# Weaving the compression and gate units into the first eight attention maps of a float32 transformer pair

## The chip, the cores and the metric

One NeuronCore of a Trainium2 (trn2) chip runs the whole program. The metric is the device time of one execution in microseconds (us); the number given is the median of the runs. Engines are called as the profile calls them: PE (TensorE), PEld (its weight loads), DVE (VectorE), ACT (ScalarE), POOL (GpSimd) and SP (SyncE, which only issues transfers here).

## The reference

Two transformer blocks on 512 tokens of width 1024, batch 1, all in float32. The first block has a sliding-window attention with sinks (8 heads), a sparse attention of three branches (compressed, selected, window; 8 heads), sigmoid gates, a feed-forward part with a causal convolution. The second has MLA, differential and memory attention. What the change touches, cut from the reference:

```python
def first_block(x, ...):
    h = rmsnorm(x, norm_mix[l])
    proj = h @ w_in[l]
    (qa, ka, va, qb, kc, vc, ksl, vsl, kw, vw, g_nsa, g_a, g_b) = jnp.split(proj, IN_OFFSETS, axis=-1)
    y_a = swa_sink_attention(heads(qa), heads(ka), heads(va), attn_sinks[l], table_a)   # softmax over [logits, sink]
    k_cmp = compress(heads(kc), cmp_pos_k[l], cmp_w1_k[l], cmp_w2_k[l])
    v_cmp = compress(heads(vc), cmp_pos_v[l], cmp_w1_v[l], cmp_w2_v[l])
    y_b = nsa_attention(heads(qb), k_cmp, v_cmp, ...)
    merged = sigmoid(g_a) * (y_a @ w_up_a[l]) + sigmoid(g_b) * (y_b @ w_up_b[l])

def compress(kv, pos, w1, w2):      # blocks of 32 tokens, stride 16
    blocks = kv[:, idx] + pos
    return gelu(blocks @ w1) @ w2
```

The inputs are those of a seeded generator; the second block also needs cosines and sines of the token positions (rope).

## The kernel before

Every float32 operand of a product is split into a high part (fp32r) and a low part (what the high part leaves over), and each product is three matmuls, high by high, high by low, low by high (`three`, L1424 to L1426).

**Units.** The weights come from device memory as a stream of units of 128x1024, one after the other, in two buffers each. A unit `c` goes through four hands: SP loads it to `RAW` (when the low part of unit c-2 is made), ACT copies the high part to `WHI` (`stream`, L485, when unit c-2 has been used by PE), POOL subtracts and writes `WLO` (L471), PE multiplies. `unit_used` counts the units that PE is done with. A gate unit (`gate_a`, "ga") is a full product of 24 matmuls of 128x512 into one PSUM bank; DVE then scales it into `X` (L982) and ACT takes its sigmoid (L592). A compression unit ("cmp") is 12 matmuls of 128x256; four of them make the keys' hidden layer, four the values', both in bank 2. The table `GC` sets their order: 13 units, five gates and eight compressions, between the value projection and the attention. The other three gates are `GA_FILL`, put into attention steps -1, 1 and 3.

**Attention.** `attention("ab")` runs over 24 maps: maps 0 to 7 are the window heads with sinks, maps 8 to 23 the sparse ones. Each engine has its own loop, in which step `i` handles several maps at different stages:
- PE, step i: `scores` of map i+2 (12 matmuls for a sink map), a filler unit, `turn` of map i (transposes of the probabilities, L1569), `values` of map i-1 (12 matmuls);
- DVE, step i: `biased` of map i+1 (bias and maximum, L1052), `normed` of map i (L1061 adds the sink, L1062 reciprocal, L1087 scales the probabilities in place, in SBUF), then the evacuation of a gate if there was one, then the low parts of the turned map i-1 (L943), then the low part of the output of map i-2;
- ACT, step i: the high parts of the turned map i-1 (L636), the exponentials of map i+1 (L653), in maps with sinks each preceded by a 128x1 exponential of the sink (L644, four a map), then the `stream` of a filler, then the high part of the output of map i-2 (L675).

Every engine takes its instructions strictly in this order; a wait at one holds all behind it. Before the maps ACT also computes the sines (L606, L607), whose arguments DVE prepares (17 small operations from L1001 to L1018) among the 13 units, and the gelu of the compressed hidden layer (L608), which PE turns at step 0 and multiplies at step 2 (`compressed`). At step 8 ACT takes the sigmoids of gates 5, 6 and 7. After the maps comes `merge`: four rounds of two gate units (g_b) and one output unit each.

## Time and profile before

| | us |
|---|---|
| median of 3 runs | 1278.14 (1277.75 to 1278.21) |
| the profiled execution, its own time | 1277.79 |
| its span, first to last instruction | 1276.0 |
| PE busy | 1144.6 (90%) |
| DVE busy | 677.4 (53%) |
| ACT busy | 556.5 (44%) |
| POOL busy | 388.1 (30%) |
| mean granted TensorE clock | 0.925 |

The page is of one execution. Times in the trace count from the start of the span. The compression and gate units run from about 118 to 177 us of the span, the eight sink maps from there to about 246 us. Matmuls are pipelined: a row's duration is longer than the distance to the next row, so what a group of matmuls costs is read from the starts of rows.

### The profile page before, as it was taken

To read this page: it belongs to the slowest core of one execution; us is meant where nothing else is said; L and a number is where in the kernel's file an instruction comes from. 1 tells how busy PE (TensorE), PEld (TensorE's weight loads), DVE (VectorE), ACT (ScalarE), POOL (GpSimd) and SP (SyncE) were. 2 spreads that over 40 slices of the span, in tenths; PEclk is the share of its full clock that TensorE was granted. 3 is DMA by queue.
4 is the path that set the end of the run, shared out by engine and by line. 5 is a ranking of instruction groups with operands and counts; after the bars stand their busy time and mean duration, and the time that the engine had idled before them with its cause. 6 is when DMAs were issued, how large, how long until landed. Compare 5 with 4: busy or idle time off the path is not lost.

```text
span 1276.0 us, 15992 instructions
## 1 busy us (share of the span) xinstructions
PE 1144.6 (90%) x5378; PEld 954.3 (75%) x5378; DVE 677.4 (53%) x1486; ACT 556.5 (44%) x1139; POOL 388.1 (30%) x170
## 2 busy tenths in 40 slices
PE   6999789999999999999999999998988886656888
PEld 3788668887787877888888888886866775555777
DVE  4427427766754466444454432142777376677851
ACT  5224256755543334444444434243334355534631
POOL 2235542000014443444444445344442300000013
PEclk9999798799999999999999999998998966866999
DMA  5453331101113332222222243222221200000003
GB/s 182 101 171 109 121 104 50 38 17 34 34 34 104 127 104 95 83 99 99 99 97 88 95 134 113 83 99 99 99 83 59 90 1 1 1 33 17 1 17 115
DMA packets 34451, 99.81 MB, mean 78 GB/s; under 512 B 5675, under 2 KB 7851, under 8 KB 34219
## 3 DMA queue, kind: packets, MB, share of 16 engines
q1 hardware_dynamic: 24444, 84.45, 19.8%
q10 hardware_dynamic: 9952, 14.64, 3.8%
q8 instruction: 33, 0.54, 0.2%
q14 instruction: 22, 0.18, 0.1%
HBM read 96.84 MB, written 5.61 MB: 80 GB/s over the span
## 4 chain that ended last, share of the span: by engine, by line
issue 61%; POOL 14%; PE 13%; DVE 7%; ACT 2%; DMA 1%; POOLq 1%; ACTq 0%; DVEq 0%
POOL WLO L471 14%; PE PS L1424 4%; PE PS L1426 3%; PE PS L1425 3%; DVE BLO L943 1%; PE PS L1569 1%; DVE PB L1052 1%; PE PS L1724 1%; DVE PB L1087 1%; DMA X<-xT 1%; DVE PB L1160 1%; ACT PB L653 1%; POOLq L467 0%; DVE BLO L1337 0%; DVE HLO L1337 0%
## 5 line engine op out<-in xcount | busy, mean ns | idle before, releaser
L471 POOL TENSOR_TENSOR WLO<-RAW,WHI 128x1024 fp32r<-128x1024 f32 x158 | 385.7, 2442 | 876.5 <-ACT WHI L485 876.3
L485 ACT ACTIVATE WHI<-RAW 128x1024 fp32r<-128x1024 f32 x160 | 169.0, 1057 | 376.0 <-PE PS L1426 348.7
L1424 PE MATMUL PS<-HHI,WHI 128*128 128x512 f32 x648 | 260.9, 403 | 23.4 <-POOL WLO L471 12.8
L1425 PE MATMUL PS<-HLO,WHI 128*128 128x512 f32 x648 | 257.5, 397 | 0.0
L1426 PE MATMUL PS<-HHI,WLO 128*128 128x512 f32 x648 | 257.0, 397 | 0.0
L1424 PEld LDWEIGHTS PS<-HHI,WHI 128*128 128x128 f32 x648 | 125.2, 193 | 54.7 <-issue 15.0
L1424 PE MATMUL PS<-BHI,WHI 128*128 128x512 f32 x368 | 146.1, 397 | 2.5 <-DVE BLO L943 1.3
L1425 PEld LDWEIGHTS PS<-HLO,WHI 128*128 128x128 f32 x648 | 125.0, 193 | 26.2 <-issue 0.8
L1426 PEld LDWEIGHTS PS<-HHI,WLO 128*128 128x128 f32 x648 | 124.7, 192 | 26.4
L1425 PE MATMUL PS<-BLO,WHI 128*128 128x512 f32 x368 | 144.4, 392 | 0.0
L1426 PE MATMUL PS<-BHI,WLO 128*128 128x512 f32 x368 | 144.3, 392 | 0.0
L1424 PE MATMUL PS<-BHI 128*128 128x256 f32 (+10 forms) x316 | 111.3, 353 | 22.4 <-ACT PB L653 9.7
L943 DVE TENSOR_TENSOR BLO<-PS,BHI 128x256 fp32r<-128x256 f32 (+4 forms) x196 | 90.3, 512 | 45.9 <-ACT BHI L549 14.7
L1425 PE MATMUL PS<-BLO,BHI 128*128 128x256 f32 (+10 forms) x316 | 104.6, 331 | 0.0
L905 DVE TENSOR_TENSOR PS<-PS,PB 128x512 f32<-128x512 f32 x63 | 43.9, 697 | 114.2 <-PE PS L1426 112.9
L1426 PE MATMUL PS<-BHI,BLO 128*128 128x256 f32 (+10 forms) x316 | 104.4, 331 | 0.0
L653 ACT ACTIVATE PB<-PB,ST 128x256 f32<-128x256 f32 (+2 forms) x192 | 95.6, 500 | 16.5 <-DVE ST L1052 14.4
L1424 PEld LDWEIGHTS PS<-BHI 128*128 128x128 f32 (+2 forms) x316 | 66.2, 210 | 31.9 <-ACT PB L653 10.2
L1424 PEld LDWEIGHTS PS<-BHI,WHI 128*128 128x128 f32 x368 | 69.8, 190 | 21.1 <-issue 4.1
L1569 PE MATMUL PS<-IDN,PB 128*128 128x128 f32 x368 | 63.8, 312 | 24.3 <-DVE BLO L943 17.1
L636 ACT ACTIVATE BHI<-PS 128x256 fp32r<-128x256 f32 (+3 forms) x144 | 50.9, 420 | 74.0 <-PE PS L1564 42.8
L1426 PEld LDWEIGHTS PS<-BHI,WLO 128*128 128x128 f32 x368 | 69.7, 189 | 14.9
(234 smaller groups left out, 1665.0 us busy)
## 6 DMA issues: line engine op xcount, KB each, us to landing
RAW<-wstream SPq DMA_DIRECT2D x160, 512.0 KB, 3.2
X<-xT ACTq DMA_DIRECT2D x4, 512.0 KB, 9.9
bias_b<-bias_rows ACTq DMA_DIRECT2D x2, 1024.0 KB
FX<-bias_b ACTq DMA_DIRECT2D x8, 256.0 KB, 2.6
X<-xT ACTq DMA_DIRECT2D x8, 256.0 KB, 3.4
outT<-X ACTq DMA_DIRECT2D x8, 256.0 KB, 2.5
bias_a<-bias_rows ACTq DMA_DIRECT2D x1, 1024.0 KB
FX<-bias_a ACTq DMA_DIRECT2D x8, 128.0 KB, 2.5
```

Source lines behind the costliest of these rows:

```text
L471: pool.tensor_tensor(WLO[:, s, :], RAW[:, s, :], WHI[:, s, :].bitcast(F), ALU.subtract).then_inc(split_lo, 1)
L485: act.activation(WHI[:, c % 2, :], RAW[:, c % 2, :], ACT.Copy).then_inc(split_hi, 1)
L636: ins = act.activation(*turned_aps(m, pt, q, 0), ACT.Copy)
L653: ins = act.activation(dst, src, ACT.Exp, bias=stat(m, NMAX)[:, q:q + 1], scale=sc, accum_out=stat(m, SUM)[:, q:q + 1])
L905: dve.tensor_tensor(PS[:, bank, :], PS[:, bank, :], RSTD, ALU.mult).then_inc(scaled, 1)
L943: return dve.tensor_tensor(dst_lo, src, dst_hi.bitcast(F), ALU.subtract)
L1052: ins = dve.tensor_tensor_reduce(prob_of(m, q), PS[:, b, o:o + nk], bias_of(m, q), -m["scale"], init, ALU.add, ALU.min, stat(m, NMAX)[:, q ...
L1087: ins = dve.tensor_scalar(ap, ap, w, None, ALU.mult)
L1424: pe.matmul(dst, a[0], b[0], start=first, stop=False, **kw)
L1425: pe.matmul(dst, a[0], b[1], start=False, stop=False, **kw)
L1426: return pe.matmul(dst, a[1], b[0], start=False, stop=last, **kw)
L1569: ins = pe.transpose(PS[:, 3 + b, o + j * P:o + (j + 1) * P], pr[:, p0:p0 + P], IDN[:, :])
```

## The change

The gate and compression units are now 16 in one table. Four (`AHEAD`) stand before the attention; the other 12 stand at steps -1 to 6, one before the `turn` of the step (`PRE`) and, at steps -1 to 2, one after it (`POST`). The sigmoids of all eight gates are taken at ACT's step 8. The sines and their arguments move to `merge`: DVE's 17 operations to round 0, ACT's to round 1, their use to round 2. The gelu moves to ACT's step 3, `compressed` to PE's steps 3 and 4. The exponential of the sink is one instruction of 128x4 for a map, after the map's others, and not four of 128x1; a negated copy of the sinks (`NSINK`) serves the maximum. The blocks of the keys now lie in the tiles that the turned maps 1, 3, 5 use, those of the values in the tiles of maps 2, 4, 6, and map 0 is turned into tile 18 too (`CB`, `turned_slot`), so that ACT's L636 has new waits: for map 0 on compression unit 3, for map 1 on `values` of map 0, for map 2 on compression unit 7. Units 2 to 7 of the gates all go to bank 5, and each waits for the evacuation of the one before.

```diff
-GC = [("ga", 0), ("cmp", 0), ("ga", 1), ("cmp", 1), ("cmp", 2), ("ga", 2), ("cmp", 3), ("cmp", 4),
-      ("ga", 3), ("cmp", 5), ("cmp", 6), ("ga", 4), ("cmp", 7)]
-GA_BANK = [0, 1, 5, 3, 4, 5, 5, 5]
-GA_FILL = {-1: 5, 1: 6, 3: 7}
+AHEAD = [("ga", 0), ("cmp", 0), ("ga", 1), ("cmp", 1)]
+PRE = {-1: ("ga", 2), 0: ("ga", 3), 1: ("cmp", 4), 2: ("cmp", 6), 3: ("ga", 4), 4: ("ga", 5), 5: ("ga", 6), 6: ("ga", 7)}
+POST = {-1: ("cmp", 2), 0: ("cmp", 3), 1: ("cmp", 5), 2: ("cmp", 7)}
+GC = AHEAD + [f[i] for i in range(-1, 7) for f in (PRE, POST) if i in f]
+GA_BANK = [3, 1] + [5] * 6
...
+        CB = (18, 14)
+        def turned_slot(name, m):
+            if name != "ab":
+                return GROUP[name][1][m["n"] % 2]
+            return PT_AB[m["i"] % 2] if m["i"] else 18
...
                         if m["n"] > 2:
                             act.wait_ge(A["pv"], m["n"] - 2)
-                        pt = pts[m["n"] % 2]
+                        if name == "ab" and i - 1 == 0:
+                            used(gc_unit("cmp", 3))
+                        if name == "ab" and i - 1 == 1:
+                            act.wait_ge(A["pv"], 1)
+                        if name == "ab" and i - 1 == 2:
+                            used(gc_unit("cmp", 7))
+                        pt = turned_slot(name, m)
...
+                    if name == "ab" and i - 1 in PRE:
+                        stream(gc_unit(*PRE[i - 1]) + 2)
...
                             for q in qs:
-                                if m.get("sink"):
-                                    act.activation(stat(m, SINK)[:, q:q + 1], row("sinks", 8)[:, m["h"]:m["h"] + 1],
-                                                   ACT.Exp, bias=stat(m, NMAX)[:, q:q + 1], scale=-1.0)
...
+                        if m.get("sink"):
+                            ins = act.activation(stat(m, SINK), stat(m, NMAX), ACT.Exp,
+                                                 bias=row("sinks", 8)[:, m["h"]:m["h"] + 1])
...
+                    if name == "ab" and i - 1 in POST:
+                        stream(gc_unit(*POST[i - 1]) + 2)
+                    if name == "ab" and i == 3:
+                        act.activation(FX[:, 6, :], PS[:, 2, :], ACT.Gelu_apprx_tanh).then_inc(gelu_done, 1)
...
                     if name == "ab" and i == 8:
-                        for n in (5, 6, 7):
+                        for n in range(NH):
                             gate_a(n)
...
+                    if name == "ab" and i in POST:
+                        gc(*POST[i])
+                    if name == "ab" and i in (3, 4):
+                        compressed(i)
```

**PE at map 0.** In the rows, `PS<-IDN,PB` is `turn`, `PS<-WHI,BHI` and its neighbours a compression unit, `PS<-HHI,WLO` the end of a gate unit, `PS<-BHI` `scores`. Before, `scores` of map 3 stand behind the turn of map 0:

```order
L1569 MATMUL PS<-IDN,PB 128x128 [waits ga_done,ab_normed]
L1569 MATMUL PS<-IDN,PB 128x128 x2
L1569 MATMUL PS<-IDN,PB 128x128 [waits ga_done,ab_normed]
L1569 MATMUL PS<-IDN,PB 128x128 x3
L1424 MATMUL PS<-BHI 128x128 [waits ab_biased]
L1425 MATMUL PS<-BLO,BHI 128x128
L1426 MATMUL PS<-BHI,BLO 128x128
```

Now:

```order
L1444 MATMUL PS<-HHI,WLO 128x512
L1595 MATMUL PS<-IDN,PB 128x128 [waits ga_done,ab_normed]
L1595 MATMUL PS<-IDN,PB 128x128 x2
L1595 MATMUL PS<-IDN,PB 128x128 [waits ga_done,ab_normed]
L1595 MATMUL PS<-IDN,PB 128x128 x3
L1442 MATMUL PS<-WHI,BHI 128x256 [waits split_lo,cb_lo]
L1443 MATMUL PS<-WLO,BHI 128x256
L1444 MATMUL PS<-WHI,BLO 128x256
```

The turn now has gate unit 3 ahead of it and compression unit 3 behind it, and with the latter a wait for `split_lo`, POOL's low part.

**ACT at its step 1.** `BHI<-PS` are the high parts of turned map 0, `WHI<-RAW` a unit's high part, `PB,ST<-PB,ST` the exponentials of map 2. Before:

```order
L485 ACTIVATE WHI<-RAW 128x1024 [waits unit_used,raw_loaded0]
L617 ACTIVATE FX<-PS 128x512 [waits gelu_t]
L636 ACTIVATE BHI<-PS 128x128 [waits ab_turned]
L636 ACTIVATE BHI<-PS 128x2x128
L636 ACTIVATE BHI<-PS 128x2x128 [waits ab_turned]
L636 ACTIVATE BHI<-PS 128x2x128
L644 ACTIVATE ST<-RW,ST 128x1 [waits ab_biased]
L653 ACTIVATE PB,ST<-PB,ST 128x128
```

Now:

```order
L638 ACTIVATE BHI<-PS 128x128 [waits ab_turned,unit_used]
L638 ACTIVATE BHI<-PS 128x2x128
L638 ACTIVATE BHI<-PS 128x2x128 [waits ab_turned]
L638 ACTIVATE BHI<-PS 128x2x128
L496 ACTIVATE WHI<-RAW 128x1024 [waits unit_used,raw_loaded1]
L663 ACTIVATE PB,ST<-PB,ST 128x128 [waits ab_biased]
L663 ACTIVATE PB,ST<-PB,ST 128x256
L663 ACTIVATE PB,ST<-PB,ST 128x256 [waits ab_biased]
L663 ACTIVATE PB,ST<-PB,ST 128x256
L666 ACTIVATE ST<-ST,RW 128x4
L577 DMA FX<-bias_a 128x256 [waits ab_biased]
L496 ACTIVATE WHI<-RAW 128x1024 [waits unit_used,raw_loaded0]
```

The copy of map 0 has a second wait, for a used unit, and two units' high parts stand behind it, one before and one behind the exponentials.

## Rows read from the trace of the kernel before

**Rows 1.** Windows: busy us of PE, PEld, DVE, ACT, POOL; then PEclk, DMA share, GB/s:

```profile
139.00:176.00 37.00, 28.45 (x139) 23.84 (x138) 7.34 (x9) 11.08 (x12) 21.29 (x9) 0.91 0.37 118
176.00:226.00 50.00, 46.82 (x280) 39.97 (x280) 32.66 (x125) 36.43 (x122) 11.92 (x5) 0.93 0.24 80
226.00:246.00 20.00, 20.00 (x107) 18.24 (x108) 14.68 (x66) 14.42 (x51) 0.00 (x0) 0.66 0.11 27
```

**Rows 2.** Waits, 118 to 262 us: total, times, longest:

```profile
ACT WHI L485 <- PE PS L1426: 25.0, 8, 8.6
...
ACT WHI L485 <- DMA RAW<-wstream: 15.4, 4, 5.6
...
PE PS L1424 <- POOL WLO L471: 13.5, 7, 4.9
```

**Rows 3.** Timeline of PE: start, us, instruction, idle time before it:

```profile
129.62 0.79 PE L1424 MATMUL PS<-HHI,WHI 128*128 128x512 f32 x1 [4.95 <-POOL WLO L471]
...
141.49 0.48 PE L1424 MATMUL PS<-WHI,BHI 128*128 128x256 f32 x1 [2.32 <-POOL WLO L471]
...
153.88 0.35 PE L1424 MATMUL PS<-WHI,BHI 128*128 128x256 f32 x1 [2.29 <-POOL WLO L471]
...
219.82 1.75 PE L1569 MATMUL PS<-IDN,PB 128*128 128x128 f32 x7 [1.33 <-DVE BLO L943]
```

**Rows 4.** Timeline of ACT and POOL: a unit's high part and its low part:

```profile
190.17 1.05 ACT L485 ACTIVATE WHI<-RAW 128x1024 fp32r<-128x1024 f32 x1
...
191.30 2.38 POOL L471 TENSOR_TENSOR WLO<-RAW,WHI 128x1024 fp32r<-128x1024 f32 x1 [9.32 <-ACT WHI L485]
```

**Rows 5.** Timeline of PE: starts of a compression unit's first and fourth parts, of step 3:

```profile
137.58 0.28 PE L1424 MATMUL PS<-WHI,BHI 128*128 128x256 f32 x1
...
138.66 0.28 PE L1424 MATMUL PS<-WHI,BHI 128*128 128x256 f32 x1
...
207.45 0.32 PE L1424 MATMUL PS<-BHI 64*128 64x128 f32 x1
...
209.04 0.50 PE L1424 MATMUL PS<-HHI,WHI 128*128 128x512 f32 x1
...
214.61 0.93 PE L1569 MATMUL PS<-IDN,PB 128*128 128x128 f32 x7
...
215.29 0.36 PE L1424 MATMUL PS<-BHI 128*128 128x256 f32 x1
...
216.82 0.32 PE L1424 MATMUL PS<-BHI 64*128 64x128 f32 x1
```

**Rows 6.** Timeline of DVE: one rope operation, then two of `normed`:

```profile
132.09 0.20 DVE L1010 TENSOR_SCALAR KR<-COS 128x64 f32<-128x64 f32 x1
...
191.43 2.27 DVE L1061 TENSOR_TENSOR ST<-ST 128x4 f32<-128x4 f32 x1
...
217.47 1.08 DVE L1087 TENSOR_SCALAR PB<-PB,ST 128x128 f32<-128x128 f32 x4
```

**Rows 7.** Groups of ACT, 118 to 262 us: count, then busy us, mean ns:

```profile
L653 ACT ACTIVATE PB<-PB,ST 128x256 f32<-128x256 f32 x28 | 14.0, 501 | 0.3 <-DVE ST L1052 0.3
...
L644 ACT ACTIVATE ST<-RW,ST 128x1 f32<-128x1 f32 x32 | 9.2, 287 | 0.5
```

**Rows 8.** Timeline of ACT at steps 8 to 11:

```profile
241.28 1.17 ACT L636 ACTIVATE BHI<-PS 128x128 fp32r<-128x128 f32 x4 [2.41 <-PE PS L1569]
...
244.76 1.28 ACT L592 ACT_TABLE_LOAD   x1
...
246.06 1.67 ACT L592 ACTIVATE X<-X 128x512 f32<-128x512 f32 x3
...
266.07 0.38 ACT L636 ACTIVATE BHI<-PS 128x256 fp32r<-128x256 f32 x1 [6.06 <-PE PS L1564]
```

**Rows 9.** Timeline of POOL and DVE in round 1 of `merge`:

```profile
402.78 2.39 POOL L471 TENSOR_TENSOR WLO<-RAW,WHI 128x1024 fp32r<-128x1024 f32 x1 [4.81 <-ACT WHI L485]
...
405.25 0.70 DVE L905 TENSOR_TENSOR PS<-PS,PB 128x512 f32<-128x512 f32 x1 [4.13 <-PE PS L1426]
```

More of the change, by code:

```diff
@@ L594, in _ @@
             u = UNIT["gc"]
-            for c in range(13):
+            for c in range(len(AHEAD)):
                 stream(u + c + 2)
@@ L600, in _ @@
                     bias_load(1)
[L601 to L608 removed]
+                for h in (2 * c, 2 * c + 1):
+                    act.dma_start(BCMP[:, h, :], bias_c[h]).then_inc(ld_cmp, 16)
             def attention(name):
@@ L614, in attention @@
                 for i in range(-1, len(maps) + 2):
-                    if name == "ab" and i == 1:
-                        act.wait_ge(gelu_t, 1)
-                        act.activation(FX[:, 7, :], PS[:, 2, :], ACT.Copy).then_inc(gelu_copied, 1)
-                    if name == "ab" and i == 3:
-                        act.wait_ge(cmp_mm, 1)
-                        for g in range(2):
-                            half = slice(64 * g, 64 * g + 64)
-                            ins = act.activation(hi(22)[half, KC:KC + 32], PS[half, 2, 64 * g:64 * g + 32], ACT.Copy)
-                        ins.then_inc(cmp_hi, 1)
                     tile = diff_tile(maps, i - 4)
@@ L637, in attention @@
                             ins.then_inc(A["p_hi"], 1)
+                    if name == "ab" and i - 1 in PRE:
+                        stream(gc_unit(*PRE[i - 1]) + 2)
+                    if name == "ab" and i == 4:
+                        act.wait_ge(gelu_t, 1)
+                        act.activation(FX[:, 7, :], PS[:, 2, :], ACT.Copy).then_inc(gelu_copied, 1)
+                    if name == "ab" and i == 5:
+                        act.wait_ge(cmp_mm, 1)
+                        for g in range(2):
+                            half = slice(64 * g, 64 * g + 64)
+                            ins = act.activation(hi(22)[half, KC:KC + 32], PS[half, 2, 64 * g:64 * g + 32], ACT.Copy)
+                        ins.then_inc(cmp_hi, 1)
                     if i + 1 < len(maps):
@@ L1050, in biased @@
                         (b, o), (_, nk) = m["place"][q], m["spans"][q]
-                        init = row("sinks", 8)[:, m["h"]:m["h"] + 1] if m.get("sink") else 3e38
+                        init = NSINK[:, m["h"]:m["h"] + 1] if m.get("sink") else 3e38
                         ins = dve.tensor_tensor_reduce(prob_of(m, q), PS[:, b, o:o + nk], bias_of(m, q), -m["scale"], init,
@@ L1096, in attention @@
                 for i in range(-1, len(maps) + (2 if name == "ab" else 3)):
-                    if name == "ab" and i == 4:
+                    steps = [(biased, i + 1), (normed, i)]
+                    for f, j in (steps[::-1] if name == "dm" else steps):
+                        if 0 <= j < len(maps):
+                            f(A, maps[j])
+                    if name == "ab" and PRE.get(i - 1, "-")[0] == "ga":
+                        n = PRE[i - 1][1]
+                        gate_a(n, gc_unit("ga", n))
+                    if name == "ab" and i == 5:
                         dve.wait_ge(cmp_hi, 1)
@@ L1104, in attention @@
                         ins.then_inc(cmp_lo, 1)
-                    steps = [(biased, i + 1), (normed, i)]
-                    for f, j in (steps[::-1] if name == "dm" else steps):
-                        if 0 <= j < len(maps):
-                            f(A, maps[j])
-                    if name == "ab" and i - 1 in GA_FILL:
-                        n = GA_FILL[i - 1]
-                        gate_a(n, UNIT["ga"] + n - 5)
                     if name == "ab" and i - 1 in UA_FILL:
@@ L1516, in _, with gc @@
                     ins = three(PS[:, 2, 256 * w:256 * w + 256], [b[:, tp * P:(tp + 1) * P] for b in cbs],
-                                weight(u + c, j, 256, 256), tp == 0, tp == 15)
+                                weight(c, j, 256, 256), tp == 0, tp == 15)
                 ins.then_inc(unit_used, 1)
+            def gc(kind, n):
+                if kind == "ga":
+                    gate_a(n)
+                else:
+                    compress(n)
+            pe.wait_ge(proj_out, 13)
+            for kind, n in AHEAD:
+                gc(kind, n)
+            pe.wait_ge(v_lo, 4)
+            pe.wait_ge(v_hi, 5)
             def compressed(step):
-                if step == 0:
+                if step == 3:
                     pe.wait_ge(gelu_done, 1)
@@ L1559, in turn @@
                     elif "bias" in m:
-                        pe.wait_ge(ga_done, 5 if m.get("sink") else 8)
+                        pe.wait_ge(ga_done, 1 if m.get("sink") else 8)
                     for q in qs:
@@ L1600, in attention @@
                 for i in range(-2, len(maps) + 2):
-                    if name == "ab" and i in (0, 2):
-                        compressed(i)
                     if name == "mla" and i == 0:
```

108 lines of the change are left out of this document (47 added, 61 removed).

## The prediction, made before the changed kernel had run

> **What bounds the kernel now.** I read the windows of the stage first, then the totals of the waits, then the timelines of PE, ACT, POOL and DVE. Over the whole span PE is busy nine tenths of the time, so what can be gained is PE's idle time and its low clock. In the stretch of the units (139 to 176 us) PE is busy 28.45 of 37 us [rows 1]; what ends its waits is POOL's low part, 13.5 us in 7 waits from 118 to 262 us [rows 2]. The reader should see 4.95 us once and then 2.3 us at every second compression unit [rows 3]: a compression unit keeps PE for 4 x 0.36 = 1.45 us (0.36 from starts 137.58 and 138.66, three parts apart) [rows 5], while the next unit for the same buffer takes 0.1 + 1.05 us on ACT and 2.4 us on POOL (190.17 to 193.68) [rows 4]. In the sink maps (176 to 226 us) PE is busy 46.82 of 50 us [rows 1], with a few small waits such as 1.33 us [rows 3]. From 226 to 246 us it is never idle, but the granted clock is 0.66, so most of that stretch runs at 1.2 and not 2.4 GHz [rows 1].
>
> PE's pieces at the high clock, from the starts of step 3: scores 1.6 us (207.45 to 209.04), gate unit 5.6 (to 214.61), turn 0.7 (to 215.29), values 1.5 (to 216.82) [rows 5]. From the start of compression unit 1 (137.6) to the scores of map 8 (227.8) PE has seven compression units (10.2), six gates (33.4), scores of maps 0 to 7 (13.0), six turns (4.3), five values (7.6) and the small `compressed` work (1.8), 70 us in all, and takes 90. **20 us are idle or low clock**; the change can only work on these.
>
> **The change, part by part.** Nothing before 139 us moves: the four units ahead are the first four of before, and the 4.95 us gap stays. From there I lay the pieces end to end in the new order, each at its earliest start by the waits in the code.
>
> *Steps -2 to 0.* Scores of maps 0 and 1 run to 142.6, over the wait of 2.3 us at 141.5. Gate 2 to 148.2, compression 2 to 149.7, scores 2 to 151.3. The unit for gate 3 could only be copied once gate 2 was used: 148.3 + 1.1 + 2.4 = 151.9, a wait of 0.5. Gate 3 to 157.5, turn 0 to 158.2, compression 3 to 159.7.
>
> *Steps 1 and 2, where the change makes a wait of its own.* ACT's copy of turned map 0 waits for compression 3 and takes 1.1 us (1.17 in [rows 8]) to 160.9; behind it stands the high part of compression 4, to 162.0, then POOL to 164.5. PE has finished scores 3 at 161.3: **3.2 us idle**. ACT then has 2.2 us of exponentials and the high part of compression 5 (165.3), POOL to 167.7, PE ready at 166.7: 1.1 idle. Then compression 5 and values 0 end at 170.8, and only now may map 1 be copied. The same chain again: 3.2 idle before compression 6, 1.1 before compression 7, which ends at 180.4; the copy of map 2 waits for that, so gate 4 has its unit at 185.2 and not at 183.5, 1.7 idle. The five waits and the 0.5 make 10.8 us.
>
> *Steps 3 to 6.* Each has a gate of 5.6 us and about 10 us of PE work. ACT has at most the copy 1.1, a unit 1.05, exponentials 2.2, the output 0.6, and at steps 3 and 4 table loads of 1.28 [rows 8] with gelu and copy of 0.6 each: 7 us. DVE was busy 32.66 us in the 50 us of the sink maps, in which more than five steps lie [rows 1], so some 6 us a step. Both hide. PE: gate 4 to 190.8, scores 8 at 213.6, with gate 7 (5.6) still to come, so 219.2 for the same work that before was done at 227.8: **8.6 us ahead**.
>
> *Sink exponential.* 32 instructions of 0.287 us [rows 7] become 8. They overlapped the accumulator reads of their neighbours: a map's exponentials go from about 2.7 to 0.4 + 3 x 0.5 + 0.3 = 2.2 us. It lies off PE's path except in the chain of steps 1 and 2, where the 2.2 are counted.
>
> *Steps 6 to 11.* Gate 7 ends at 222.7, turn 6 at 223.4, scores 9 at 227.1. ACT: copy of map 6 to 224.4, a unit to 225.5, the eight exponentials of map 8 (3.4) to 228.9, output 229.5; so the copy of map 7 starts at 229.5, where before it started at 241.28 [rows 8]: 11.8 ahead. Before, ACT waited 2.41 us there and works nearly without a pause until its wait of 6.06 at 266.07 [rows 8]; it sets the pace of steps 8 to 10. Exactly there the change adds five sigmoids. Three took 1.67, so one is 0.53 [rows 8]: 2.65 us, all on the path. What remains is 9.1.
>
> *Sines and arguments in merge.* DVE's 17 operations of 0.20 us [rows 6] with 0.03 between them are 3.9 us in round 0; DVE idles 4 to 5 us while PE runs a unit, the row of 405.25 shows 4.13 [rows 9]. If POOL's low part falls into them they get up to 2.3 us longer (see below). PE has no reserve there: the low part that starts at 402.78 ends at 405.17, and PE's unit before it ends just then, since DVE can scale its result at 405.25 [rows 9]. Anything by which DVE is late delays the next unit. Bounds: 0, and the 1.6 us by which 3.9 + 2.3 is over DVE's idle 4.6. I take 0.5, nearer to none, since only part of the operations read twice from SBUF. ACT's sines fall into its wait for DVE: 0.
>
> *Low clock from the new waits.* After the 4.95 us wait the next gate unit took 8.0 us to the next start (129.62 to 137.58) instead of 5.6: 2.4 lost. At 141.49 the first matmul took 0.48, and at 153.88 0.35, against 0.28 warm [rows 3, 5]: after 2.3 us of waiting the clock fell the first time and not at once the second. Lower bound for two waits of 3.2 and three of 1.1 to 1.7: nothing, since the piece behind the first is itself followed by a wait. Upper bound: 2.4 for each long and 1.2 for each short, 8.4. I take 2, because only compression 5 and 7, values 0 and the head of gate 4 stand on the path there and a low clock costs each at most its length.
>
> **Sum** against the profiled execution's own time, 1277.79: 11.8 - 2.65 - 0.5 - 2 = 6.65 us, so 1271.1; the median stands 0.35 over that execution: **1271.5**.
>
> **A rule that speaks against it.** The row at 191.43 shows L1061, an operation of 4 elements with both operands in SBUF, taking 2.27 us, and it ends at 193.70, 0.02 us behind POOL's low part, which began at 191.30 [rows 4, 6]. The Trainium skill (SBUF, State Buffer: Who interferes with whom) says that DVE and GpSimd share a port pair as an exclusive lock, which also DVE's two-port modes take; the row agrees for L1061. The sum takes L1061 and L1087 (1.08 us for four) [rows 6] as free. Now 12 low parts fall into steps -1 to 6 where three did.
>
> **The rivals.**
> 1. *The lock decides (chance 0.07, slower).* Place: `normed` of maps 0 to 6. If L1061 or L1087 stands behind a low part in each, the probabilities are ready at most 2.27 us later; were this on PE's path in seven maps, 15.9 us are lost, 1271.5 + 15.9 = 1287.4. It decides from where `normed` is later than the filler ahead of the turn. For it: with two low parts in each of steps -1 to 2, POOL works 4.8 us of every 7 to 13. Against it: by my layout `normed` of map 5 ends at about 202 and its turn starts at 211, so a gate unit covers it; and PE's waits for DVE before were 1.3 us at most [rows 3].
> 2. *The clock stays low (0.06, slower).* The five waits come within 24 us. If each costs 2.4, as the gap at 129.62, that is 12 instead of 2: 1281.5. For it: the same 0.91 of mean clock with gaps of 2.3 [rows 1]. Against it: gates run again from 185.2, and a gate's second half was at full speed even behind 4.95.
> 3. *The low clock of 226 to 246 comes back (0.19).* It came while PE was never idle [rows 1], so nothing above excludes it. There 8.4 us of work (scores 8 to turn 7) took 13.4, 5.0 lost. ACT's copy of map 7 comes 2.4 behind turn 7 in my layout, which covers that much: 2.6 to 5.0 lost, 1274.1 to 1276.5.
> 4. *More is won (0.13).* The clock does not fall (2), merge costs nothing (0.5) and the five sigmoids hide behind waits (2.65): 1271.5 - 5.1 = 1266.4.
>
> The forecast has 0.55, between 1269 and 1274.
>
> **How the numbers follow.** A measurement of this kernel can tell about 0.2% (2.6 us) from no change: 1275.6 to 1280.7 is "the same". Faster: forecast 0.55, rival 4 0.13, about half of rival 3, 0.10: 0.78. Same: the rest of rival 3, 0.09. Slower: rivals 1 and 2, 0.13. The range goes from 1266.5, the end of rival 4, to 1276.5, the end of rival 3; outside lie rivals 1 and 2 and a little of 4.
>
> **What would show it.** In the changed profile PE should wait for POOL twice for about 3.2 us (before compression units 4 and 6) and three times for 1 to 2, ACT's copy of map 0 should be ended by PE's compression unit and that of map 1 by `values`; DVE should show several L1061 or L1087 of over 2 us without PE waiting for them; ACT should be without a pause for some 20 us at steps 8 to 10, with eight sigmoids in a row of 4.3 us; the scores of map 8 should start near 214, the copy of map 7 near 229.5. Wrong it would be if PE's turns waited for DVE, if the clock were low through the gates of steps 3 to 6, or if PE waited in round 1 of merge for more than 1 us.

## The result, and the profile after

The changed kernel is **slower**: median 1284.55 us over 20 runs (1276.26 to 1289.64), against 1273.79 us (1268.04 to 1278.57) over 20 runs of the kernel before. The ratio is 1.0072 [1.0056, 1.0088], some 9 us (the medians themselves lie 10.8 apart). Forecast were 6.65 us in the other direction, and 1284.55 lies above the range. The three runs shown earlier, near 1278, lay at the upper end of what the kernel before does; beside its median over 20 runs the forecast of 1271.5 is a gain of 2.3 us only. Comparisons below use the runs of the kernel before that were made beside each variant.

Two lines of the page of the changed kernel (profiled execution: own time 1280.31 us, span 1278.5): busy time by engine, and the granted clock in 40 slices of 32 us.

```profile
PE 1145.5 (90%) x5378; PEld 956.3 (75%) x5378; DVE 677.7 (53%) x1486; ACT 552.7 (43%) x1117; POOL 387.5 (30%) x170
...
PEclk9999978899999999999999999998998966866989
```

Whole sums say nothing here: PE is busy 90% as before, and ACT 4 us less. So I use one yardstick, the **stage**: from the first matmul of gate unit 1 (the one behind the wait of 4.95 us) to the first matmul of the first output unit. It was 132.98 us before and is 141.11 now. From there to the end the two profiles have 1013.4 and 1013.5 us, so the loss lies in the stage. (A second profile of each kernel, used below, has 1020.8 and 1018.8 us there, and stages of 131.05 and 138.02: the stage is longer in every pairing, by 5 to 10 us.) Windows of the changed kernel (columns as in [rows 1]), the last one the stage itself:

```profile
133.00:170.00 37.00, 32.23 (x190) 28.45 (x188) 14.36 (x61) 16.48 (x45) 14.37 (x7) 0.91 0.31 99
170.00:220.00 50.00, 42.08 (x221) 36.64 (x222) 22.50 (x71) 23.38 (x68) 14.07 (x6) 0.83 0.22 72
220.00:240.00 20.00, 15.82 (x87) 13.24 (x86) 13.44 (x43) 9.40 (x33) 4.75 (x2) 0.90 0.21 66
123.85:264.96 141.11, 122.15 (x653) 105.70 (x653) 68.58 (x245) 69.73 (x200) 35.53 (x15) 0.85 0.23 72
```

And the stage of the kernel before, then of a second profile of each (before, changed):

```profile
129.62:262.60 132.98, 120.49 (x653) 103.58 (x654) 72.45 (x261) 76.08 (x225) 35.58 (x15) 0.87 0.24 77
123.85:254.90 131.05, 118.31 (x654) 101.76 (x654) 72.51 (x261) 76.06 (x225) 35.63 (x15) 0.88 0.24 78
128.90:266.92 138.02, 121.19 (x654) 105.92 (x654) 68.68 (x245) 70.06 (x200) 35.50 (x15) 0.84 0.23 74
```

The first stretch became better (32.23 us busy of 37, where it was 28.45), the second worse: 42.08 of 50, where it was 46.82, and at a mean clock of 0.83. Over the stage PE idles 18.96 and 16.83 us instead of 12.49 and 12.74, and its busy time did not fall (122.15 and 121.19 against 120.49 and 118.31), although the forecast counted on the low clock of before going away.

What ends the waits, 112 to 258 us (waiting engine and line, who ended it: total, times, longest):

```profile
DVE PB L1047 <- PE PS L1595: 40.1, 8, 9.5
...
ACT BHI L638 <- PE PS L1444: 19.4, 3, 7.5
...
PE PS L1442 <- POOL WLO L482: 13.5, 5, 4.9
...
PE PS L1442 <- DVE X L1001: 4.7, 3, 2.3
...
PE PS L1595 <- DVE BLO L962: 4.4, 3, 3.3
```

Against [rows 2], POOL still costs PE 13.5 us, in 5 waits instead of 7. New is a kind of wait that no step of the prediction has: a gate unit waits for L1001, DVE's `gate_a`, which empties the bank of the gate before. The waits one by one, on PE's timeline (start, duration, idle time before it), with three landmarks: compression 1, turn 6 and the scores of map 12.

```profile
123.85 0.79 PE L1442 MATMUL PS<-HHI,WHI 128*128 128x512 f32 x1 [4.94 <-POOL WLO L482]
132.31 0.28 PE L1442 MATMUL PS<-WHI,BHI 128*128 128x256 f32 x1
161.07 0.55 PE L1442 MATMUL PS<-WHI,BHI 128*128 128x256 f32 x1 [3.07 <-POOL WLO L482]
172.34 0.55 PE L1442 MATMUL PS<-WHI,BHI 128*128 128x256 f32 x1 [3.06 <-POOL WLO L482]
183.41 0.47 PE L1442 MATMUL PS<-HHI,WHI 128*128 128x512 f32 x1 [1.75 <-POOL WLO L482]
197.19 0.50 PE L1442 MATMUL PS<-HHI,WHI 128*128 128x512 f32 x1 [2.29 <-DVE X L1001]
211.04 0.51 PE L1442 MATMUL PS<-HHI,WHI 128*128 128x512 f32 x1 [1.54 <-DVE X L1001]
224.84 0.50 PE L1442 MATMUL PS<-HHI,WHI 128*128 128x512 f32 x1 [0.87 <-DVE X L1001]
232.04 0.93 PE L1595 MATMUL PS<-IDN,PB 128*128 128x128 f32 x7
239.75 0.66 PE L1595 MATMUL PS<-IDN,PB 128*128 128x128 f32 x2 [3.31 <-DVE BLO L962]
261.51 0.38 PE L1442 MATMUL PS<-BHI 64*128 64x256 f32 x1
```

The waits before compression 4 and 6 (3.07, 3.06) and gate 4 (1.75) are there as forecast. Those before gates 5, 6 and 7 are not. Gates 4 to 7 also take 7.33 to 7.39 us each from the start of the first row to the end of the last (7.2 from start to start), where one at the high clock takes 5.7 (5.6 from start to start). Lengths of units below are of the first kind. DVE's timeline shows why gate 5 waits:

```profile
191.55 0.35 DVE L1047 CUSTOM_DVE_ANT_0 PB<-PS,FX,NSINK 128x128 f32<-128x128 f32 x1 [4.49 <-PE PS L1595]
...
193.45 3.09 DVE L1082 TENSOR_SCALAR PB<-PB,ST 128x128 f32<-128x128 f32 x4
196.46 0.68 DVE L1001 TENSOR_TENSOR X<-PS,PB 128x512 f32<-128x512 f32 x1
```

and PE's turn of map 3 and POOL's low part stand in the same stretch:

```profile
190.58 0.93 PE L1595 MATMUL PS<-IDN,PB 128*128 128x128 f32 x7
193.30 2.37 POOL L482 TENSOR_TENSOR WLO<-RAW,WHI 128x1024 fp32r<-128x1024 f32 x1 [7.04 <-ACT WHI L496]
```

Gate 4 is done at 190.7 and could be emptied at once. But on DVE `gate_a` stands behind `biased` and `normed`. `biased` (L1047), here of map 5, writes the half of PB that turn 3 has only just read, so it starts at 191.55, behind the turn that stands *behind* gate 4 on PE. `normed` (L1082, of map 4) follows, drawn out from 1.07 to 3.09 us by a low part on POOL (193.30 to 195.67), and only then `gate_a`, to 197.14. Gate 5 starts at 197.19. In the kernel before, only every second step had a gate in bank 5, and none of the three gates among its maps waited.

That gives two parts of the loss to tell apart. **Theory A**: the order on DVE, `gate_a` behind work that waits for the next turn. **Theory B**: the lock, POOL's low part inside `normed`. Rival to both: POOL's waits in steps 1 and 2, with the low clock behind them, are the loss.

### The profile page after: what moved, and what is told of

Read it like the earlier page. It is cut to its first block, busy times and chain, and to the rows that moved or that the text cites. A ratio compares the mean times of both kernels' runs of the same rounds, so it can differ in the third digit from the quotient of the medians.

```text
span 1278.5 us, 15974 instructions
## 1 busy us (share of the span) xinstructions
PE 1145.5 (90%) x5378; PEld 956.3 (75%) x5378; DVE 677.7 (53%) x1486; ACT 552.7 (43%) x1117; POOL 387.5 (30%) x170
## 4 chain that ended last, share of the span: by engine, by line
issue 56%; PE 18%; POOL 13%; DVE 9%; ACT 3%; DMA 1%; POOLq 1%; ACTq 0%; DVEq 0%
POOL WLO L482 13%; PE PS L1442 5%; PE PS L1443 5%; PE PS L1444 5%; PE PS L1595 2%; PE PS L1750 1%; DVE BLO L962 1%; DVE PB L1047 1%; DMA X<-xT 1%; DVE PB L1082 1%; ACT PB L663 1%; DVE PB L1316 1%; DVE PB L1155 1%; DVE BLO L1355 0%; DVE HLO L1355 0%
## 5 line engine op out<-in xcount | busy, mean ns | idle before, releaser
L1444 PE MATMUL PS<-HHI,WLO 128*128 128x512 f32 x648 | 258.0, 398 | 0.0
L1444 PEld LDWEIGHTS PS<-HHI,WLO 128*128 128x128 f32 x648 | 125.6, 194 | 27.2
L1444 PE MATMUL PS<-BHI,WLO 128*128 128x512 f32 x368 | 143.9, 391 | 0.0
L1443 PE MATMUL PS<-BLO,BHI 128*128 128x256 f32 (+10 forms) x316 | 103.7, 329 | 0.0
L1444 PE MATMUL PS<-BHI,BLO 128*128 128x256 f32 (+10 forms) x316 | 103.1, 327 | 0.0
L638 ACT ACTIVATE BHI<-PS 128x256 fp32r<-128x256 f32 (+3 forms) x144 | 50.6, 421 | 111.2 <-PE PS L1595 48.0
L1444 PEld LDWEIGHTS PS<-BHI,WLO 128*128 128x128 f32 x368 | 69.5, 189 | 14.7
```

The lines of the kernel that those rows point to most:

```text
L638: ins = act.activation(*turned_aps(m, pt, q, 0), ACT.Copy)
L1443: pe.matmul(dst, a[0], b[1], start=False, stop=False, **kw)
L1444: return pe.matmul(dst, a[1], b[0], start=False, stop=last, **kw)
```

## The experiments

For all twelve runs beside the two profiles already shown: stage length, PE's idle time in it (length less busy), the stretch from the start of gate 4 to the start of turn 6 inside it (the prediction laid out 37.5 us for it), the distance from gate unit 1 to the *fifth* output unit, and the ratio to the kernel before. One profile each; two where two numbers stand. The low clock falls partly elsewhere in each profile, ahead of every edit too: gate unit 1 alone took 7.1 to 8.5 us to the next start. The stretch is less touched by that than the stage: 48.6 and 48.2 in the two profiles of the changed kernel.

| kernel | stage, us | PE idle | gate 4 to turn 6 | to 5th output unit | ratio, 95% |
|---|---|---|---|---|---|
| before | 132.98, 131.05 | 12.5, 12.7 | - | 201.87, 203.71 | 1 |
| changed | 141.11, 138.02 | 19.0, 16.8 | 48.6, 48.2 | 209.99, 212.37 | 1.0072 [1.0056, 1.0088] |
| evacuation first | 131.23 | 13.4 | 42.0 | 203.83 | 1.0025 [1.0000, 1.0050] |
| high parts early | 122.94 | 10.0 | 41.2 | 194.64 | 0.9952 [0.9925, 0.9979] |
| short low parts | 129.59 | 11.8 | 40.7 | 202.19 | one run, 1281.44 us |
| three sigmoids | 137.82 | 16.9 | 48.1 | 212.21 | one run, 1288.14 us |
| sigmoids at step 10 | 134.90 | 17.3 | 47.0 | 207.57 | 1.0081 [1.0051, 1.0111] |
| sink exponential alone | 129.00 | 13.2 | - | 198.99 | 0.9987 [0.9969, 1.0006] |
| filled waits | 136.50 | 13.4 | 48.6 | 208.19 | 1.0075 [1.0050, 1.0100] |
| order and high parts | 116.43 | 8.0 | 37.3 | 190.73 | 0.9927 [0.9904, 0.9950] |
| all three | 119.44, 119.77 | 7.0, 7.0 | 38.8, 38.8 | 188.26, 188.58 | 0.9892 [0.9857, 0.9926], 0.9886 [0.9860, 0.9913] |

### 1. The evacuation first on DVE

```diff
+                    if name == "ab" and i >= 4 and PRE.get(i - 1, "-")[0] == "ga":
+                        n = PRE[i - 1][1]
+                        gate_a(n, gc_unit("ga", n))
                     steps = [(biased, i + 1), (normed, i)]
...
-                    if name == "ab" and PRE.get(i - 1, "-")[0] == "ga":
+                    if name == "ab" and i < 4 and PRE.get(i - 1, "-")[0] == "ga":
```

> The changed kernel with one edit: from DVE's step 4 on, the gate's evacuation out of bank 5 stands first in the step, ahead of biased and normed. Stage time is counted from the first matmul of gate unit 1 to the first matmul of the first output unit: 132.98 us before the change, 141.11 with it. Theory A (the gate waits for bank 5 because its evacuation is queued behind biased and normed, and each such wait drops the clock for 3.4 us of the gate that follows): PE's waits of 2.29, 1.54 and 0.87 us before gates 5 to 7 vanish, those three gates take 5.6 to 5.9 instead of 7.35 us, stage 131 to 134. Theory B (POOL's lock lengthens normed and that alone is the loss): the 3 us L1082 groups stay and the turns now wait for DVE instead, stage 138 or more. Rival C (the gates are slow for a reason other than the waits): waits gone, gates still 7.3, stage about 136.

DVE's timeline of this variant:

```profile
187.97 0.69 DVE L1001 TENSOR_TENSOR X<-PS,PB 128x512 f32<-128x512 f32 x1 [3.72 <-PE PS L1447]
188.73 0.35 DVE L1047 CUSTOM_DVE_ANT_0 PB<-PS,FX,NSINK 128x128 f32<-128x128 f32 x1
...
190.63 3.11 DVE L1082 TENSOR_SCALAR PB<-PB,ST 128x128 f32<-128x128 f32 x4
```

and PE's at gate 5:

```profile
192.02 0.50 PE L1445 MATMUL PS<-HHI,WHI 128*128 128x512 f32 x1
```

No wait before gates 5 to 7, gates 5 and 6 take 5.76 and 5.72 us, and the stage is 131.23, near the lower end of what theory A expected. Gate 7 is the exception to theory A: it did not wait, and still ran at the low clock, for 7.89 us:

```profile
214.84 0.80 PE L1445 MATMUL PS<-HHI,WHI 128*128 128x512 f32 x1
```

`normed` still takes 3.11 us: it costs the gates nothing once their evacuation no longer queues behind it. Turn 7 still waits 2.71 us for DVE. From gate 4 to turn 6 there are 42.0 us instead of 48.2 to 48.6; most of the rest by which the stage is shorter than in the first profile of the changed kernel lies where nothing was edited. The medians (1277.16 against 1272.97) give back about two thirds of the loss.

### 2. The lock taken away

POOL's low part computes 64 of 1024 columns for four units, gates 6 and 7 and the first two output units; the kernel leaves out most of the low part of their products. These are the low parts that POOL makes in steps 4 to 7.

```diff
+            for c in range(2, 36):
+                n = 64 if UNIT["gc"] + 14 <= c < UNIT["gc"] + 18 else 1024
+                pool.wait_ge(split_hi, c + 1)
+                pool.tensor_tensor(WLO[:, c % 2, 0:n], RAW[:, c % 2, 0:n], WHI[:, c % 2, 0:n].bitcast(F),
```

> Left out: POOL makes only 64 of the 1024 columns of the low part for the four units that fall into steps 4 to 7 (gates 6 and 7, the first two output units), so these products lack most of their low part. Nothing else is changed; PE, ACT and DVE issue the same instructions. If POOL's low part blocks DVE's normed there (theory B), the four L1082 take 1.1 us instead of 2.9 to 3.1 and L1056 0.16 instead of 2.06, and PE's waits before gates 5 to 7 fall from 2.29, 1.54 and 0.87 to about 0.3, 0 and 0, the wait of turn 7 from 3.31 to about 1.3; stage 131 to 135. If DVE's operations are slow there for another reason, they stay at 3 us and the stage at 140 to 142.

`normed` on DVE, and gate 5 on PE:

```profile
196.08 1.07 DVE L1087 TENSOR_SCALAR PB<-PB,ST 128x128 f32<-128x128 f32 x4
```

```profile
197.81 0.50 PE L1447 MATMUL PS<-HHI,WHI 128*128 128x512 f32 x1 [0.26 <-DVE X L1006]
```

2.02 us less of `normed`, and the wait fell from 2.29 to 0.26; those of gates 6 and 7 vanished, turn 7 waits 1.41 and not 3.31. The stage, 129.59, is a little below the 131 to 135 expected; gate 7 again took 7.35 us with no wait before it. So A and B are not rivals: the wait needs the order *and* the lock, and either one's removal takes nearly all of it. The Trainium skill (SBUF — State Buffer, Who interferes with whom) says that `tensor_scalar` can enter a mode in which DVE uses both port pairs, and that DVE and GpSimd then block each other, the one that issues later waiting for the whole instruction of the other. The trace agrees: 3.09 us with a low part beside it that began 0.15 us earlier, 1.07 without.

### 3. The high parts early on ACT

`stream` of the unit in `PRE` goes ahead of the copy of the turned map, that of the unit in `POST` ahead of the exponentials; DVE keeps the change's order.

```diff
+                    if name == "ab" and i - 1 in PRE:
+                        stream(gc_unit(*PRE[i - 1]) + 2)
...
-                    if name == "ab" and i - 1 in PRE:
-                        stream(gc_unit(*PRE[i - 1]) + 2)
+                    if name == "ab" and i - 1 in POST:
+                        stream(gc_unit(*POST[i - 1]) + 2)
...
-                    if name == "ab" and i - 1 in POST:
-                        stream(gc_unit(*POST[i - 1]) + 2)
```

> The changed kernel with ACT's two unit copies moved: the one behind PRE ahead of the copy of the turned map, the one behind POST ahead of the exponentials. If PE's waits of 3.07, 3.06 and 1.75 us for POOL come from ACT's order, as the prediction laid out, compression units 4 and 6 and gate 4 find their unit ready or wait under 1 us; compression 5 and 7 wait about 1 us each; the pieces behind them are no longer at low clock (compression 4 and 6 at 1.6 instead of 2.9 us, gate 4 at 5.7 instead of 7.3). Stage 141.1 to about 131 to 134. If POOL or the loads were the limit (two units a step in 7 us), the waits only move to compression 5 and 7 and stay near 3 us each: stage 138 to 140.

PE's waits, 150 to 230 us:

```profile
163.49 1.29 PE L1595 MATMUL PS<-IDN,PB 128*128 128x128 f32 x7 [2.96 <-DVE BLO L962]
172.26 0.36 PE L1442 MATMUL PS<-WHI,BHI 128*128 128x256 f32 x1 [0.70 <-POOL WLO L482]
188.17 0.50 PE L1442 MATMUL PS<-HHI,WHI 128*128 128x512 f32 x1 [1.46 <-DVE X L1001]
199.54 0.61 PE L1442 MATMUL PS<-HHI,WHI 128*128 128x512 f32 x1 [0.71 <-DVE X L1001]
224.45 1.75 PE L1595 MATMUL PS<-IDN,PB 128*128 128x128 f32 x7 [1.98 <-DVE BLO L962]
```

The waits of 3.07, 3.06 and 1.75 for POOL are down to one of 0.70, and one of 2.96 for DVE came in at turn 1. The stage is 122.94 us, 8 us below the lower end of what was expected: I had not seen that the waits of gates 5 to 7 would shrink too (1.46, 0.71 and none). The low parts now start about 1 us ahead of `normed` and not inside it: ahead of gate 5, L1056 took 1.35 us instead of 0.16, but the four L1082 took 1.07 instead of 3.09. Both stretches gain: compression 1 to gate 4 takes 42.1 us (51.1 and 48.6 in the changed kernel), gate 4 to turn 6 41.2. This variant, **two `stream` calls of the change moved, is faster than the kernel before** (1267.27 against 1272.97). The change's idea was sound; its place for the high parts was not.

### 4. Five sigmoids left out, or moved

Left out: the sigmoids of gates 0 to 4, so the kernel leaves those gates unsquashed in the output. Moved: all eight from ACT's step 8 to its step 10, where it waits for PE.

```diff
-                        for n in range(NH):
+                        for n in (5, 6, 7):
```

> Left out: the sigmoids of gates 0 to 4 (ACT takes three at step 8, as before the change), so the merged output uses five gates without their sigmoid. If ACT sets the pace of steps 8 to 10, as predicted, the stage shortens by the five sigmoids, 2.65 us, to 138.4; if they hide behind PE or DVE, it stays within 0.5 of 141.1.

```diff
-                    if name == "ab" and i == 8:
+                    if name == "ab" and i == 10:
                         for n in range(NH):
```

> Edit: the changed kernel with the eight sigmoids of the gates at ACT's step 10 instead of 8, nothing else. ACT had a wait of some 6 us for PE in step 10. If the path of steps 8 to 10 is ACT's, as the prediction had it, the stage falls by 4.3 less what then stands on the path: from 141.11 to 137 to 138, the copy of map 7 to the scores of map 12 from 20.8 to 16.5 to 17.5 us, and leaving five of eight out (137.82) is no better than this. Rival: they only move to a later place on the path: stage near 141, or the second output unit as late as in the changed kernel (from gate 1: before 150.21).

In the changed kernel the eight took 4.27 us:

```profile
244.51 1.28 ACT L603 ACT_TABLE_LOAD   x1
245.80 4.27 ACT L603 ACTIVATE X<-X 128x512 f32<-128x512 f32 x8
```

From the copy of map 7 to the scores of map 12 there are 20.8 us now, where it was 17.9 in both profiles of before. That looks like the 2.65 of the forecast, and the stage of 137.82 without the five looked like its proof. It is not: the second profile of the changed kernel has a stage of 138.02 with all eight, and from the copy to the scores it is 21.1 us with eight and 21.1 us with three. As I read these profiles, two limits of nearly the same length lie there side by side: ACT with its sigmoids (then PE waits 0.96 and 0.82 us), or PE at the low clock behind its wait of 3.31 (then it does not wait), and leaving out the five took only one of them away. Moved to step 10, they cut the stage to 134.90 and the stretch from the copy to the scores to 18.2 us, where 16.5 to 17.5 were expected. (Part of the stage is the clock's: gate 7, which runs ahead of both places, took 5.72 us here.) But the second output unit then came 21.0 us behind the first, where it was 17.2 and 19.9, and so at 155.93 against 158.34 and 157.92; the ratio stayed at 1.0081. Whether the sigmoids count where PE is faster is asked again in experiment 6.

### 5. The waits for POOL filled with work

```diff
-                    for q in qs:
+                    for q in list(qs) * (3 if m.get("sink") and m["i"] in (3, 4) else 1):
```

> Edit: the changed kernel with the scores of maps 3 and 4 computed three times over on PE (24 matmuls more each, 3.3 us, same result to the same place, signalled after the last), so that PE works through the two waits of 3.06 us before compression units 4 and 6. Nothing waits for these scores earlier. Theory: the low clock behind these waits comes from PE's idleness. Then compression 4 and 6 take 1.67 and not 2.9, turns 1 and 2 0.93 and not 1.28 to 1.7, compression 7 1.67 and not 2.3; part of the 4 us comes back as waits for POOL of about 1 us before compression 5 and 7, which the slow PE had covered; the fourth output unit at 188 to 190 instead of 192.5. Rival: the clock falls there whatever PE does (it fell from 226 to 246 us in the kernel before with PE never idle): the units stay at 2.9 us, and the whole is as long as the changed kernel or up to 1 us longer.

PE's waits in steps 1 and 2:

```profile
163.83 0.35 PE L1442 MATMUL PS<-WHI,BHI 128*128 128x256 f32 x1 [0.30 <-POOL WLO L482]
166.78 0.36 PE L1442 MATMUL PS<-WHI,BHI 128*128 128x256 f32 x1 [0.53 <-POOL WLO L482]
174.52 0.36 PE L1442 MATMUL PS<-WHI,BHI 128*128 128x256 f32 x1 [0.30 <-POOL WLO L482]
177.47 0.36 PE L1442 MATMUL PS<-WHI,BHI 128*128 128x256 f32 x1 [0.53 <-POOL WLO L482]
183.85 0.47 PE L1442 MATMUL PS<-HHI,WHI 128*128 128x512 f32 x1 [1.75 <-POOL WLO L482]
```

The theory on the cause holds: with PE at work through the gap, compression 4 and 6 take 1.66 us each, where it was 2.90 and 2.89 (2.22 and 2.89 in the second profile of the changed kernel), turns 1 and 2 take 0.93, compression 7 1.66. So the low clock there (0.41 us a matmul at 1.2 GHz against 0.28 at 2.4 GHz) came of PE's standing still. But little was to be had: part returned as waits of 0.53 before compression 5 and 7, and gate 4 starts 47.3 us behind compression 1, where it was 48.6 in the second profile of the changed kernel (48.5 to 49.8 in four variants whose edits come later, 51.1 in its first profile, whose gate 2 ran at the low clock too). That is 1.3 us or somewhat more; the fourth output unit came at 190.96, above the 188 to 190 expected, and the ratio shows nothing (1.0075). So the pace of these steps is set by the round from PE to ACT to POOL: with PE at the high clock, the waits of 0.53 stood in place of the slow matmuls.

### 6. All together, and the repeats

"Order and high parts" joins experiments 1 and 3; "all three" also has the sigmoids at step 10.

(In the first text "theory B" means the waits for POOL in steps 1 and 2, not the lock.)

> Edit: the changed kernel with three orders moved at once: from DVE's step 4 the gate's evacuation stands ahead of biased and normed, on ACT the PRE unit's high part stands ahead of the turned map's copy and the POST unit's ahead of the exponentials, and the eight sigmoids stand at ACT's step 10 instead of 8. Stage = start of the first matmul of gate unit 1 to the first matmul of the first output unit: before 132.98, changed 141.11, first edit alone 131.23, second alone 122.94. If the waits of the gates for their bank (theory A) and the waits for POOL in steps 1 and 2 (theory B) are separate places, both gains add: waits for POOL under 1 us each, no wait before gates 5 to 7, those gates 5.7 us: the second alone had 1.46 + 0.71 of such waits and one gate 1.6 too long, so stage 119 to 121 with the sigmoids where they were; with them behind the wait of ACT at step 10 a further 2.0 to 2.65 less: stage 116.5 to 118.5, and a median 14 to 17 us under before (about 1258). Rival: the clock. The first edit alone saw gate 7 at 1.2 GHz without any wait of PE; if taking waits away only moves the low clock, stage 121 to 124, some 10 us under before. Rival for the sigmoids: moved to step 10 they delay the copy of a later map by the same 4.3 us: no gain from them in the stage and the second output unit later.

> Edit: the changed kernel with the gate's evacuation first on DVE from step 4 and both units' high parts early on ACT, the eight sigmoids at ACT's step 8 as in the change. This is the all_three kernel with the sigmoids put back. Measured to the start of the fourth output unit, from the first matmul of gate unit 1 (before 184.68, changed 192.79 and 192.31, all three 171.06). Theory: where PE runs mostly at the high clock ACT sets the pace of steps 8 to 10, so the sigmoids cost 2.65 to 4.3 there: fourth output unit at 173.5 to 175, median 2.5 to 4 us over all_three. Rival: they fall into PE's slow stretches, as in the changed kernel, where leaving five out moved the fourth output unit by 0.4 only: 171 to 172, medians within 1 us.

> The all_three kernel unchanged, for a second profile and to stand beside x7 on the same chip: ratio 0.987 to 0.991 to before, stage 118.5 to 120.5, fourth output unit at 170 to 172.

The repeat of "all three" came as expected throughout (ratio 0.9886, stage 119.77, fourth output unit at 171.38). All waits of PE in "all three", from gate unit 1 to the first output unit, but for one of 0.26 and one of 0.25:

```profile
127.03 0.80 PE L1445 MATMUL PS<-HHI,WHI 128*128 128x512 f32 x1 [4.95 <-POOL WLO L482]
...
149.56 0.47 PE L1445 MATMUL PS<-HHI,WHI 128*128 128x512 f32 x1 [0.72 <-POOL WLO L482]
163.69 1.75 PE L1598 MATMUL PS<-IDN,PB 128*128 128x128 f32 x7 [2.97 <-DVE BLO L962]
174.75 0.36 PE L1445 MATMUL PS<-WHI,BHI 128*128 128x256 f32 x1 [0.70 <-POOL WLO L482]
223.91 1.75 PE L1598 MATMUL PS<-IDN,PB 128*128 128x128 f32 x7 [1.38 <-DVE BLO L962]
238.40 0.41 PE L1598 MATMUL PS<-IDN,PB 128*128 128x128 f32 x2 [0.67 <-DVE BLO L962]
```

PE's idle time in the stage is 7.0 us, and the kernel is 14 us faster than the one before in two comparisons on two occasions (medians 1259.81 against 1274.34, and 1258.93 against 1273.12). This is the best version found. Its stage missed the expected 116.5 to 118.5 by about 1 us, the median the expected 1258 by 1 to 2. Without the sigmoids' move the median is 1261.93, 3.0 us more, as the theory on ACT's pace expected; but the two intervals overlap (0.9904 to 0.9950 against 0.9860 to 0.9913), and the profile speaks for the rival: stage 116.43, fourth output unit at 170.72. From the copy of map 7 to the scores of map 12 it took 19.5 us, against 18.3 and 18.5 with the sigmoids at step 10, but its gate 7 ran at the high clock (5.75 us) and theirs did not (6.91, 6.96). So the sigmoids' price beside a fast PE stays open.

The sink exponential alone, in the kernel before:

```diff
+                        if m.get("sink"):
+                            ins = act.activation(stat(m, SINK), stat(m, NMAX), ACT.Exp,
+                                                 bias=row("sinks", 8)[:, m["h"]:m["h"] + 1])
```

> Edit: the kernel before with only one part of the change, one sink exponential a map (8 instead of 32) and the negated sinks in a buffer of their own. The prediction costed it off PE's path except in steps 1 and 2 of the new order: so here the median moves by 0 to -1 us, stage 132 to 133. Rival: ACT sets the pace of steps 8 to 10 and of the sink maps too, then each of the last maps gains 0.5: stage 129 to 131, median 2 to 4 us less.

-1.7 us in the medians, with an interval from -4 to +1: between no effect and the rival's 2 us. Its stage (129.00) is in the rival's range, but one profile against two that differ by 1.9 us cannot settle it.

> The changed kernel unchanged, once more profiled, to see what repeats. If the numbers of the stage are the kernel's and not one execution's: stage 140.5 to 141.7, gate units 4 to 7 of 7.3 us each behind waits of 1.75, 2.3, 1.5, 0.9, five waits for POOL of 3.1, 3.1, 1.75, 0.7 and 4.9. Rival: the clock falls at other places in another execution, then single pieces differ by 1 us and more while their waits stay.

> The kernel before once more, profiled. If what its first profile showed is the kernel's own: stage 132.98 +- 0.5, fourth output unit at 184.7, waits of 2.3 us at every second compression unit, and the low clock (0.66) in the stretch of scores 8 to turn 7. Rival: the place of the low clock differs from one execution to the next: the waits the same to 0.05 us, the stage off by 1 to 3 us.

Both rivals on scatter hold for the most part. The waits of over 1 us up to turn 7 repeat to 0.1 us (before 4.95 and 4.94, 2.32 and 2.32, 1.33 and 1.33; changed 3.07 and 3.06, 2.29 and 2.28, 1.54 and 1.54), but the stage moves by 2 to 3 us between two executions of the same code, in large part through where the low clock falls, and the rest of the span, in which nothing was edited, by more: from the first output unit to the end it took 1013.4 and 1020.8 us in the two profiles of before, 1013.5 and 1018.8 in those of the change. A difference of one profile below 3 us is none. Not everything about the clock moves, though: the low clock of rows 1, from the scores of map 8 on, came again in the second profile of before (0.65 over 20 us), and gates 4 to 7 of the changed kernel ran at 7.2 to 7.4 us in both of its profiles.

## Why the prediction was wrong

**The failed step: "Steps 3 to 6 ... Both hide."** From the start of compression unit 1 the layout can be held against two profiles of the changed kernel (first, second):

| stretch | forecast | measured |
|---|---|---|
| compression 1 to gate 4 | 47.6 | 51.1, 48.6 |
| gate 4 to turn 6 | 37.5 | 48.6, 48.2 |
| turn 6 to the copy of map 7 | 6.8 | 8.7, 8.7 |
| copy of map 7 to scores 12 | 20.6 (17.9 + 2.65) | 20.8, 21.1 |

The second line is the miss: 11 us in three steps. 4.7 of them are the three waits for L1001 (2.29 + 1.54 + 0.87), the rest four gates at 7.2 instead of 5.6 from start to start, of which gate 4 stands behind the wait of 1.75 that the prediction had. With the waits gone the layout's 37.5 us came true: 37.3 in "order and high parts". Together with the other lines it makes 14 to 17 us, which is the 6.65 forecast as gained and the 9 lost. I had costed DVE by its *sum* in these steps, 6 us of work in 10, and found room. The room was there (DVE idles 4.49 us ahead of the row at 191.55), but at the wrong end: it lies ahead of `biased`, because of a wait for the turn of the map two before (`prev2`) that I did not read, and the evacuation that PE needs lies behind it. Experiment 1 shows it by the order alone: 6 of the 11 us went, and what stayed is mainly gate 4 and gate 7 at the low clock. A second term of the same step is missing too: `normed` grew by 2 us under POOL's low part (experiment 2), which the sum took as free.

Of the prediction's three signs of being wrong, two came: a turn waited for DVE (turn 7, 3.31 us), and the clock was low in the gates of steps 3 to 6 (mean 0.77 in each). The copy of map 7 was to start 91.9 us behind compression 1; it started at 108.4 and 105.5, later than before the change (103.7 and 102.6).

**Steps -2 to 2.** Right in their places and nearly in their sizes: 3.2 forecast and 3.07, 3.06 measured, 1.7 and 1.75. The waits of 1.1 before compression 5 and 7 did not show, since the slow compression 4 and 6 covered them; with PE at the high clock they came, as 0.53 (experiment 5). ACT's copy of map 0 waited for PE's compression unit as said (7.5 us, L638 for L1444). That of map 1 was ended by `values` of map 0, as said: the row of its wait names L1444 again, but that is the third matmul of `three`, which `values` uses too, and the copy starts at 167.72, 0.04 us after the last matmul of `values` 0 (167.41 + 0.27).

**Low clock, 2 us.** In steps 1 and 2 it was worth 1.3 or somewhat more (experiment 5), so the 2 that I took were of the right size. Not foreseen was the low clock in the gates behind: 1.6 us in each of gates 4 to 7, three of them behind waits that I did not have.

**Eight sigmoids, 2.65 us on the path.** The stretch has the forecast length, but not by their doing alone: with three it is as long. That this line of the sum came out right was luck.

**Merge, 0.5 us.** Too much: PE waits 0.76 us at its begin and 1.31 us at its end in both kernels, and between these two waits lie 60.88 us before (388.62 to 449.50) and 61.02 now (390.99 to 452.01). One of the moved operations did run under a low part, at 392.71, for 2.37 instead of 0.20 us, and nobody waited:

```profile
392.63 2.40 POOL L482 TENSOR_TENSOR WLO<-RAW,WHI 128x1024 fp32r<-128x1024 f32 x1 [1.78 <-ACT WHI L496]
392.71 2.37 DVE L1176 TENSOR_SCALAR COS<-COS 128x64 f32<-128x64 f32 x1
```

**Rival 1, the lock** (chance 0.07) named the right mechanism and part of the right place. It took PE's turn as the one who waits and found a gate unit to cover it; the gate unit itself was the one who waited. Its point of decision, "where `normed` is later than the filler ahead of the turn", should have read "where anything behind `normed` on DVE is wanted by PE". Turn 7 did wait, 3.31 us, 1.9 of them by the lock (1.41 in experiment 2). **Rival 2**, the clock after the five waits: it did fall behind the three long ones, but in steps 1 and 2 that cost little, since the slow units covered waits that would have come anyway; **rival 3**'s low clock at scores 8 did not come there, but at turn 7, behind its wait of 3.31.

## What to carry to other kernels

Before calling an engine's work hidden, list for each thing that another engine needs *where in the queue it stands and what the first instruction ahead of it waits for*: a consumer's evacuation behind work that waits for that consumer's next step is a loop, however idle the engine is. Put what frees a buffer (an evacuation, the high part of the next weights) ahead of what merely comes next; here that alone turned 9 us lost into 11 us won (medians 1261.93 against 1273.12), and with the sigmoids moved as well into 14. And take two profiles before reading a difference of 3 us out of one; the long waits repeat, the clock's place only in part.

## What the runs showed of the hardware

After a wait of only 0.87 us the next gate unit took 7.35 us (mean granted clock 0.77 in it), as long as after 2.29; after 0.72 us, before gate 3, it took 5.70, and after 0.71, before gate 6 in "high parts early", 7.35. In the kernel with the sigmoids at step 10, whose code is the same up to there, the same 0.87 cost nothing (5.72, clock 1.00). So the price of a wait is not in proportion to its length, nor the same in each execution. It can also come with no wait: gate 7 started without one in experiment 1 (7.89 us), in experiment 2 (7.35) and in both profiles of "all three" (6.91 and 6.96), where its first matmuls ran at 0.63 us for 512 columns (0.40 at the high clock):

```profile
211.36 0.79 PE L1445 MATMUL PS<-HHI,WHI 128*128 128x512 f32 x1
211.95 0.63 PE L1446 MATMUL PS<-HLO,WHI 128*128 128x512 f32 x1
```

What sets this one off no run here has separated.
